# Scan heads: capped differences, directions summed before one product

## The edit

The minimum no longer stands by itself. Two caps, one for each direction, are made at the start of a layer from the triangles of ones: 80 where an element is kept, -200 where it is not. For each direction and each chunk one instruction subtracts the column and takes the minimum with the cap, so the exponential of a masked element is zero. The products of B and C are copied once for a group, without a mask. GpSimd adds the two directions right after the exponential, and VectorE multiplies the sum once, over half the columns. On ScalarE the exponential of the differences now comes before that of the row sums, and TensorE waits for the product where it waited for the sum.

```diff
+    cap_made = sem("cap_made", 2)
...
         def add_directions(h):
-            pool.wait_ge(*g_done.at(h + 1))
+            pool.wait_ge(*e_done.at(h + 1))
             g.tensor_tensor(E[:, h % 2, 0, :], E[:, h % 2, 0, :], E[:, h % 2, 1, :], ALU.add).then_inc(gs_done.handle, 1)
...
                     half = slice(64 * (h % 2), 64 * (h % 2) + 64)
-                    act.wait_ge(*seg_read.at(h + 1))
+                    act.wait_ge(*seg_done.at(h + 1))
+                    sc.activation(E[:, h % 2, :, :], E[:, h % 2, :, :], ACT.Exp).then_inc(e_done.handle, 1)
                     if h >= 4:
                         act.wait_ge(*y_read.at(h // 2 - 1))
                     sc.activation(EA[half, (h // 2) % 2, :, :].rearrange("p d l -> p (d l)"),
                                   BANK[half, 2:4, :].rearrange("p b s -> p (b s)")[:, P:P + 768], ACT.Exp).then_inc(ea_done.handle, 1)
-                    act.wait_ge(*seg_done.at(h + 1))
-                    sc.activation(E[:, h % 2, :, :], E[:, h % 2, :, :], ACT.Exp).then_inc(e_done.handle, 1)
...
         def seg(h):
             dve.wait_ge(*ab_mm.at(h + 1))
+            dve.wait_ge(*cap_made.at(2))
             if h >= 2:
                 dve.wait_ge(*y_mm.at(h - 1))
-            columns = AS[:, :, h:h + DIR + 1:DIR].rearrange("p c d -> p d c").unsqueeze(3).to_broadcast([P, 2, QT, P])
-            v.tensor_tensor(E[:, h % 2, :, :].rearrange("p d (c l) -> p d c l", l=P),
-                            BANK[:, 2:4, :].rearrange("p d (c l) -> p d c l", l=P), columns, ALU.subtract).then_inc(seg_read.handle, 1)
-            dve.wait_ge(*seg_read.at(h + 1))
-            v.tensor_scalar(E[:, h % 2, :, :], E[:, h % 2, :, :], 80.0, None, ALU.min).then_inc(seg_done.handle, 1)
+            for d in range(2):
+                for c in range(QT):
+                    at, col = slice(P * c, P * c + P), column(d, h)
+                    ins = v.scalar_tensor_tensor(E[:, h % 2, d, at], BANK[:, 2 + d, at], AS[:, c, col:col + 1], CAP[:, d, :],
+                                                 ALU.subtract, ALU.min)
+            ins.then_inc(seg_done.handle, 1)
 
         def weigh(h):
-            dve.wait_ge(*e_done.at(h + 1))
-            v.tensor_tensor(E[:, h % 2, :, :], E[:, h % 2, :, :], CB[:, :, :], ALU.mult).then_inc(g_done.handle, 1)
+            dve.wait_ge(*gs_done.at(h + 1))
+            if h % 8 == 0:
+                dve.wait_ge(*cb_done.at(h // 8 + 1))
+            v.tensor_tensor(E[:, h % 2, 0, :], E[:, h % 2, 0, :], CB[:, :], ALU.mult).then_inc(g_done.handle, 1)
...
-        def mask_products(grp):
+        def keep_products(grp):
+
             dve.wait_ge(*cb_mm.at(grp + 1))
-            for d in range(2):
-                v.tensor_tensor(chunks(CB[:, d, :]), chunks(bank(6)), con[("le", "ge")[d]].unsqueeze(1).to_broadcast([P, QT, P]),
-                                ALU.mult).then_inc(cb_done.handle, 1)
+            v.tensor_copy(CB[:, :], bank(6)).then_inc(cb_done.handle, 1)
...
                     at_low(3)
+                    for d in range(2):
+                        v.tensor_scalar(CAP[:, d, :], con[("le", "ge")[d]], 280.0, -200.0, ALU.mult, ALU.add)\
+                            .then_inc(cap_made.handle, 1)
...
         def within(h):
             t, half, grp = h // 2, 64 * (h % 2), h // 8
-            pe.wait_ge(*gs_done.at(h + 1))
-            if h % 8 < 2:
-                pe.wait_ge(*cb_done.at(2 * grp + 2))
+            pe.wait_ge(*g_done.at(h + 1))
```

More of the change, by code:

```diff
@@ L185, in build_trunk @@
                 ("x_tok", 40, [P, QT, 512], F32), ("s_in", 48, [P, 2, 3, SEQ], F32), ("b_tok", 60, [P, QT, P], F32),
-                ("cs", 62, [P, SEQ], F32R), ("exp_cs", 64, [P, 2, 2, 384], F32), ("cb", 70, [P, 2, SEQ], F32),
+                ("cs", 62, [P, SEQ], F32R), ("exp_cs", 64, [P, 2, 2, 384], F32), ("cb", 70, [P, SEQ], F32), ("caps", 72, [P, 2, P], F32),
                 ("e", 74, [P, 2, 2, SEQ], F32), ("mh_sc", 82, [P, 4, SEQ], F32R), ("ml_sc", 90, [P, 4, SEQ], F32R),
@@ L197, in build_trunk @@
     PTS, S, PR, BIAS = (rm[n] for n in ("probs_t", "scores", "probs", "bias_t"))
+    CAP = rm["caps"]
     XT, SIN, BT, CS, EA, CB, E = (rm[n] for n in ("x_tok", "s_in", "b_tok", "cs", "exp_cs", "cb", "e"))
@@ L247, in build_trunk @@
     tok_tr, tok_copied = sem("tok_tr", 10), sem("tok_copied", 10)
-    cb_mm, cb_done, xs_done, st_mm, sin_done = sem("cb_mm", 2), sem("cb_done", 4), sem("xs_done", 12), sem("st_mm", 12), sem("sin_done", 12)
-    ab_mm, seg_read, seg_done, e_done, ea_done, g_done, gs_done, y_mm = (
-        sem(n, SSD_HEADS) for n in ("ab_mm", "seg_read", "seg_done", "e_done", "ea_done", "g_done", "gs_done", "y_mm"))
+    cb_mm, cb_done, xs_done, st_mm, sin_done = sem("cb_mm", 2), sem("cb_done", 2), sem("xs_done", 12), sem("st_mm", 12), sem("sin_done", 12)
+    ab_mm, seg_done, e_done, ea_done, g_done, gs_done, y_mm = (
+        sem(n, SSD_HEADS) for n in ("ab_mm", "seg_done", "e_done", "ea_done", "g_done", "gs_done", "y_mm"))
     yo_mm, y_read, t_read, z_copied, y_comb = (sem(n, 8) for n in ("yo_mm", "y_read", "t_read", "z_copied", "y_comb"))
@@ L871, in _ @@
                     if s == GROUP_AT[grp] + 1:
-                        mask_products(grp)
+                        keep_products(grp)
                     if 0 <= s - GROUP_AT[grp] - 1 < 3:
```

## What the kernel has to compute

```python
def ssd_chunked(xs, dt, a, bm, cm):
    ...
    a_cs = jnp.cumsum((dt * a).reshape(b, c, t, g, e), axis=2)
    lower = jnp.tril(jnp.ones((t, t), dtype=bool))[None, None, :, :, None, None]
    seg = a_cs[:, :, :, None] - a_cs[:, :, None, :]
    decay = jnp.exp(jnp.where(lower, seg, -jnp.inf))
    cb = jnp.einsum('bclgn,bcsgn->bclsg', Cc, Bc)
    y_diag = jnp.einsum('bclsge,bcsgep->bclgep', cb[..., None] * decay, X)
    ...
def ssd_mixer(...):
    ...
    y_fwd = ssd_chunked(xs, dt[:, :, 0], a[0], bm, cm)
    y_bwd = flip(ssd_chunked(flip(xs), flip(dt[:, :, 1]), a[1], flip(bm), flip(cm)))
    y = y_fwd + y_bwd + d_skip.astype(f32)[:, None] * xs
```

## Where the time went without the edit

| | |
|---|---|
| median of three runs | 1838.47 us (1838.09 to 1840.45) |
| the profiled execution: its time, its span | 1838.6 us, 1836.8 us |
| granted TensorE clock, mean | 0.99 |
| busy: TensorE, VectorE, ScalarE, GpSimd | 95%, 53%, 37%, 45% of the span |
| 300 to 370 us (scan stage of layer 1), busy TensorE, VectorE | 63.1 us, 56.0 us |
| 430 to 500 us (scan stage of layer 1), busy TensorE, VectorE | 62.1 us, 52.7 us |

### One profiled run, no edit

One profiled execution on the slowest core, in us unless ns is written; L12 is line 12 of the kernel. 1 busy time (PEld: TensorE's weight loads), 2 busy tenths in 40 slices (PEclk: granted clock), 3 DMA queues, 4 the chain that ended last, 5 costly groups with the idle time before them and its releaser, 6 DMA issues.

```text
span 1836.8 us, 19195 instructions
## 1 busy us (share of the span) xinstructions
PE 1751.4 (95%) x7428; PEld 1308.5 (71%) x7428; DVE 976.8 (53%) x1315; ACT 678.6 (37%) x917; POOL 826.6 (45%) x411
## 2 busy tenths in 40 slices
PE   4999999898999999999999999998998999999999
PEld 2765557676777888888877555676776788888887
DVE  3257666856776455432223666579475944544200
ACT  4434434334334333332233444523353343333221
POOL 2331224556644555554434211255566455555543
PEclk9999999999999999999999999999998999999999
DMA  5321212121122322323223212121211222223233
GB/s 143 94 80 55 77 46 69 47 68 58 57 81 87 97 92 92 97 93 95 95 92 95 67 55 78 37 67 58 70 58 58 92 92 92 92 92 101 86 95 109
DMA packets 42955, 147.27 MB, mean 80 GB/s; under 512 B 4880, under 2 KB 5648, under 8 KB 42864
## 3 DMA queue, kind: packets, MB, share of 16 engines
q1 hardware_dynamic: 42480, 145.28, 25.3%
q0 software_dynamic: 384, 0.75, 0.4%
HBM read 143.17 MB, written 2.85 MB: 79 GB/s over the span
## 4 chain that ended last, share of the span: by engine, by line
PE 80%; DVE 9%; issue 4%; POOL 3%; ACT 2%; DMA 1%; SPq 0%; DVEq 0%; POOLq 0%; ACTq 0%
PE banks L995 23%; PE banks L997 22%; PE banks L996 22%; PE banks L1077 3%; PE banks L1060 3%; PE banks L1067 2%; DVE sb_e L750 1%; DVE sb_e L747 1%; ACT sb_e L577 1%; PE banks L1154 1%; POOL sb_w_lo L333 1%; PE banks L1043 1%; DVE sb_t_normed L785 1%; DVE sb_sc_acc L910 1%; DVE sb_t_normed L765 1%
## 5 line engine op out<-in xcount | busy, mean ns | idle before, releaser
L333 POOL TENSOR_TENSOR sb_w_lo<-sb_w_raw,sb_w_hi 128x1024 fp32r<-128x1024 f32 x258 | 628.6, 2436 | 832.1 <-ACT sb_w_hi L423 832.1
L995 PE MATMUL banks<-sb_h_hi,sb_w_hi 128*128 128x512 f32 x1360 | 557.7, 410 | 22.4 <-DVE sb_h_lo L670 17.9
L423 ACT ACTIVATE sb_w_hi<-sb_w_raw 128x1024 fp32r<-128x1024 f32 x258 | 273.2, 1059 | 797.0 <-PE banks L997 794.9
L997 PE MATMUL banks<-sb_h_hi,sb_w_lo 128*128 128x512 f32 x1360 | 538.5, 396 | 0.0
L996 PE MATMUL banks<-sb_h_lo,sb_w_hi 128*128 128x512 f32 x1360 | 538.3, 396 | 0.0
L995 PEld LDWEIGHTS banks<-sb_h_hi,sb_w_hi 128*128 128x128 f32 x1360 | 258.2, 190 | 93.3 <-issue 33.7
L996 PEld LDWEIGHTS banks<-sb_h_lo,sb_w_hi 128*128 128x128 f32 x1360 | 257.7, 190 | 61.1 <-issue 6.2
L997 PEld LDWEIGHTS banks<-sb_h_hi,sb_w_lo 128*128 128x128 f32 x1360 | 257.3, 189 | 60.1
L997 PE MATMUL banks<-sb_ff_hi,sb_w_lo 128*128 128x512 f32 x352 | 138.9, 395 | 0.0
L995 PE MATMUL banks<-sb_ff_hi,sb_w_hi 128*128 128x512 f32 x352 | 138.9, 395 | 0.0
L996 PE MATMUL banks<-sb_ff_lo,sb_w_hi 128*128 128x512 f32 x352 | 138.9, 395 | 0.0
(11 more groups left out here) (181 smaller groups left out, 2328.0 us busy)
## 6 DMA issues: line engine op xcount, KB each, us to landing
sb_w_raw<-w_in SPq DMA_DIRECT2D x88, 512.0 KB, 3.5
sb_w_raw<-w_up SPq DMA_DIRECT2D x88, 512.0 KB, 3.5
sb_w_raw<-w_out SPq DMA_DIRECT2D x32, 512.0 KB, 3.5
sb_w_raw<-w_down SPq DMA_DIRECT2D x32, 512.0 KB, 3.5
sb_bias_t<-bias_rows SPq DMA_DIRECT2D x16, 448.0 KB, 4.5
sb_w_raw<-w_down SPq DMA_DIRECT2D x16, 384.0 KB, 3.1
sb_x_stream<-x_t SPq DMA_DIRECT2D x4, 512.0 KB, 6.2
out_t<-sb_x_stream SPq DMA_DIRECT2D x8, 256.0 KB, 4.0
```

The lines of the kernel that those rows point to most:

```text
L333: g.tensor_tensor(WLO[:, n % 2, :], W[:, n % 2, :], WHI[:, n % 2, :].bitcast(F32), ALU.subtract).then_inc(w_lo.handle, 1)
L423: sc.activation(WHI[:, n % 2, :], W[:, n % 2, :], ACT.Copy).then_inc(w_hi.handle, 1)
L995: mm(out, whi, hhi, start=start, stop=False)
L997: return mm(out, wlo, hhi, start=False, stop=stop)
```

## Measured

The kernel now needs 0.85% more time.

The kernel became slower by 17.0 us: 1855.26 us (median of four runs, 1853.9 to 1856.86) against 1838.28 us for the kernel before on the same chip. The ratio is 1.0085, 95% interval 1.0069 to 1.0101. The profiled execution has a span of 1852.1 us against 1836.8 us, 15.3 us more.

A forecast was written before the change was run, and what follows sets the result against it. TensorE was taken as nearly full, with only its scan-stage waits to win, about 35 us at most. Of these 7 to 9 us go per layer, 17 in all: 1838.5 - 17 = 1821.5 us; likeliest 1821, range 1807 to 1835.

The forecast's parts named there:

- The eight capped differences: VectorE, per head: eight instructions of 128 columns at 0.29 us replace subtraction and minimum, 2.3 us against 2.95, 0.6 us less.
- The product over half the columns: VectorE's product over 512 columns takes 0.7 to 0.8 us against a mean of 1.78 over 1024, 0.5 to 1 us less.
- The path of a head to TensorE: Differences, exponential, sum, product: 1.2 to 1.8 us shorter, so most of the 11.7 us of TensorE waits go.
- The combination of two heads: On VectorE behind the product: 3.0 + 1.2 becomes 2.3 + 1.3 + 0.7 us around the exponential, most of 5.6 us stays.
- The strongest way to the other side: VectorE behind GpSimd's queued sum; with small instructions of 0.4 us or more, 0.3 us lost per head, 1848 us; slower 0.09.

## Review

### Why the prediction was wrong

The forecast was a gain of 17 us, 1821 us, range 1807 to 1835. Measured were 1855.3 us, 17.0 us more than before. The main cause is the new order of sum and product: VectorE's instructions run in program order, and the product now waits there for GpSimd's sum. VectorE stood idle 87.1 us in front of the 32 products, against 28.4 us before. With the old differences kept and the sum put ahead of a product over half the columns, the kernel took 1864.0 us, 25.1 us more than before. With the new differences and the product put back ahead of the sum it took 1825.1 us, 13.8 us less than before. The two parts of the change thus work against each other, and the new order is the larger. They do not simply add up: 25.1 less 13.8 is 11.3 us, and 17.0 were measured.

TensorE shows where the new order costs. Against the kernel with the product put back first, the changed one has a span 28.8 us longer. Of this 10.3 us are matmul time (1761.1 against 1750.8 us) and 18.5 us idle time: the wait on the weighed heads is 23.6 against 13.1 us, that on the combination of two heads 10.5 against 0.5 us.

The Trainium skill, "Perfetto Trace Analysis", section "Tensor Engine Instruction (MATMUL, LD_WEIGHTS)", states that the execution queues of VectorE, ScalarE and GpSimd are strictly first in, first out. The trace agrees: in front of a waiting product VectorE started nothing for up to 6.75 us, of which 3.95 us were until the end of the exponential, 1.51 us until the sum began and 1.29 us the sum.

Point by point:

- **The eight capped differences cost 2.3 us a head.** About right: 2.15 us from the first start to the last end, 0.26 us apart. Each one is shown as 0.34 us, as neighbours overlap in the trace. Together with the copy in place of the masking and ScalarE's changed order, they are worth the 13.8 us above.
- **The product over half the columns costs 0.7 to 0.8 us.** Only in the median (0.69 us). The mean is 1.22 us and the longest 2.82 us, as the product starts the moment GpSimd ends its sum and takes its next instruction. It saved 0.56 us of the mean, near the lower end of the 0.5 to 1 us that were forecast. The Trainium skill, "SBUF — State Buffer", section "Who interferes with whom", says that a VectorE instruction with two SBUF inputs contends with a GpSimd instruction that reads the SBUF. The trace agrees: a product that started at 325.31 us beside a weight subtraction of GpSimd (325.24 us, 2.33 us long) took 2.81 us, and one that started at 332.67 us, when GpSimd had just ended its sum and started nothing until 337.76 us, took 0.69 us.
- **The path of a head to TensorE gets 1.2 to 1.8 us shorter, so most of the 11.7 us of waits per layer go.** This step failed. It summed the durations on one head's own path and put at nothing what VectorE's wait for the sum does to the next head. Of the 87.1 us that VectorE waited, 42.2 us were the sum itself, 1.3 us in each of the 32 heads, 24.8 us the rest of the exponential, and 20.1 us lay between the exponential and the sum, nearly all of it in 12 heads in which GpSimd had something else ahead in its queue. The differences of the second head began 8.56 us after those of the first, against 4.21 us before; with the product put back first they began 4.76 us after, with the sum on VectorE 5.58 us. TensorE's waits on the weighed heads stayed at 11.8 us in the first layer, in fewer and longer pieces, where most of them should have gone.
- **The combination of two heads stands behind a chain that is hardly shorter, so most of its 5.6 us stay.** By its own terms, 4.2 us before and 4.3 us after, that chain became no shorter. The size came out about right for the changed kernel, 4.6 us in the first layer, but in part by luck: the new differences paid for the new order. With the old differences and the new order TensorE's wait there grew from 11.2 to 24.1 us over both layers.
- **ScalarE's new order stood in no term.** TensorE's wait on the exponential of the row sums grew from 0.8 to 8.8 us over both layers. It is 8.1 to 8.9 us in the three faster kernels with that order too, so it does not explain the loss against them; no run shows what it costs by itself.
- **The strongest way to the other side: VectorE stands in order behind GpSimd, 1848 us.** The mechanism was the right one, the price was not. It was priced at 0.3 us a head and tied to small instructions of 0.4 us, which did not come. It should have been priced by itself: at least the sum's 1.3 us in each head, and in some heads what GpSimd has ahead of the sum. VectorE's idle time in front of the product grew by 58.7 us, 1.8 us a head.
- **The clock was left out.** Of the 15.3 us that the span grew, 9.7 us are matmuls that ran slower, the same 7428, and 5.6 us idle time of TensorE. After a wait of 3.8 us in place of 2.7 the granted clock showed 0.60 and 0.55 in the next two stretches of 4 us, where the kernel before showed 1.00: part of each at 1.2 GHz in place of 2.4. With the product put back ahead of the sum the matmuls took 1750.8 us, as before the change. A longer wait is not the whole of it: in the kernel before, the same lower clock followed a wait of 1.87 us and did not follow two of 2.65 and 2.68 us. Which waits bring it stays open, as no run held the waits fixed and changed the clock alone.

Two runs tell what the order harms. When GpSimd made the product as well, the order of a head's steps stayed and the product took 1.30 us in place of 0.69, but VectorE no longer waited for GpSimd inside a head: 1815.3 us, 25.3 us less than the kernel before (ratio 0.9864). When VectorE made the sum as well, it had 21.6 us more to do than in the changed kernel and did not wait for GpSimd there either: 1820.7 us, 18.2 us less than the kernel before (ratio 0.9891). It is the handing back from GpSimd to VectorE inside one head that costs, not the work on either. The Trainium skill, "Perfetto Trace Analysis", section "Optimizing Scalar/DVE Operations", warns that offloading between these two might not help, as they share an SBUF read port. Here moving the product to GpSimd made the kernel 40 us faster than the changed one, since it took away a wait.

How the loss divides between the idle wait and the stretched product is not fully parted. Over 32 times its median of 0.69 us the product took 16.9 us more in the changed kernel. With the product over 1024 columns put back first that excess was 13.8 us, and the time was 30 us lower, so the stretch by itself is not the cause.

### What to carry to other kernels

An intermediate result that goes VectorE, GpSimd, VectorE makes VectorE wait for GpSimd's queue, and everything behind it in program order waits too. Count the other engine's instruction and its queue as idle time of VectorE, and charge it to the next piece of work, not only to the one at hand. Less busy time on an engine says nothing if the last releaser of its next instruction has moved. And where TensorE is 95% busy, read its matmul time along with its waits: of the 15.3 us here, 9.7 us were the same matmuls taking longer, in more stretches of the lower clock.

### What was not expected of the hardware

How unevenly the same product of 512 columns behaves on the two engines: on GpSimd it took 1.26 to 1.63 us over 32 of them, on VectorE 0.69 to 2.82 us, so the means lie closer (1.40 and 1.22 us) than the medians (1.30 and 0.69 us). And the lower clock came after waits as short as 1.87 us, with matmuls of 512 columns 0.43 in place of 0.23 us apart, while a wait of 2.65 us elsewhere was followed by none.
